# Expert blocks of a mixture-of-experts layer: which expert's blocks go to which of three weight places

## The diff under test

The experts are split into 0 to 5, 6 to 10 and 11 to 15. Where the blocks of each of the three groups fit into a place's run of blocks, the second and the third group's start is moved to the first block of the second and the third place, so that the left-over blocks come at the end of each place and count as blocks of the group's last expert. Where one does not fit (`fits` is 0), the starts stay as they were. The test and the shifts are computed on VectorE, in nine steps ahead of the rows and the table; two steps of the table are gone.

```diff
--- before.py
+++ after.py
@@ -40,6 +40,7 @@
 NE, FF = 16, 512
 LWC = float(np.exp(-0.5))
 NSLOT = 3
+LANES = (0, 6, 11)
 SLOT = 4096
 BLOCK = 32
 n_slots = 2 * T + NE * BLOCK
@@ -1567,7 +1568,7 @@
         m_sil, m_hid = region(3072, 256), region(3584, 256)
         m_squares = region(0, TT, D), region(14520, 2, D)
         m_ysh = region(4096, TT, D)
-        m_before, m_rc = region(8192, P), region(8320, 112)
+        m_before, m_rc, m_lanes = region(8192, P), region(8320, 112), region(8448, 24)
         m_rw, m_bias, m_logit_parts = region(16800, KD, 32), region(8544, NE), region(17056, T)
         m_t = region(8560, 1608)
         m_table = region(10168, 96).bitcast(mybir.dt.uint32)
@@ -1613,11 +1614,12 @@
             flat16 = [m_t[:, i * 64:i * 64 + 16 * nt].rearrange("p (t x) -> p t x", t=nt) for i in range(8)]
             gt = m_t[:, 512:512 + 64 * nt].rearrange("p (a i j) -> p a i j", i=4, j=4)
             eq = m_t[:, 768:768 + 64 * nt].rearrange("p (a i j) -> p a i j", i=4, j=4)
-            by_block = m_t[:, 512:512 + 768].rearrange("p (b e) -> p b e", b=48)
+            by_block = m_t[:, 512:512 + 48 * (NE - 1)].rearrange("p (b e) -> p b e", b=48)
             over = m_t[:, 512:512 + NE * (n // BLOCK - 1)].rearrange("p (e j) -> p e j", e=NE)
             tiny = m_t[:, 1280:1280 + 160].rearrange("p (i t g) -> p i t g", i=10, t=4)[:, :, 0:nt, :]
             expert_row = m_t[:, 1440:1440 + 64].rearrange("p (i e) -> p i e", i=4)
             block_row = m_t[:, 1504:1600].rearrange("p (i b) -> p i b", i=2)
+            lane_row = m_lanes
             sums, roots = m_t[:, 1600:1600 + nt], m_t[:, 1604:1604 + nt]
             aff, sel, rank, mask, weight, gates, slot1, late = range(8)
             lower, number, block_no = m_rc[:, 0:16].rearrange("p (i j) -> p i j", i=4), m_rc[:, 16:32], m_rc[:, 32:80]
@@ -1932,13 +1934,29 @@
                 dve.step(v.reciprocal(tiny[:, 3, :, 0:1], tiny[:, 2, :, 0:1]))
                 dve.step(vmul(flat16[gates], flat16[weight], tiny[:, 3, :, 0:1].to_broadcast([P, nt, NE])))
 
+            def spread_experts(start, upto):
+
+                v, one = nc.vector, nc.vector.scalar_tensor_tensor
+                second, third, last = start[:, LANES[1]:LANES[1] + 1], start[:, LANES[2]:LANES[2] + 1], upto[:, NE - 1:NE]
+                fits, used, late_used = lane_row[:, 0:1], lane_row[:, 1:2], lane_row[:, 2:3]
+                over0, shift2 = lane_row[:, 3:4], lane_row[:, 4:5]
+                dve.step(vsub(used, third, second))
+                dve.step(vsub(late_used, last, third))
+                dve.step(v.tensor_scalar(fits, second, float(in_place[0]), None, ALU.is_le))
+                dve.step(one(fits, used, float(in_place[1]), fits, ALU.is_le, ALU.mult))
+                dve.step(one(fits, late_used, float(in_place[2] - 1), fits, ALU.is_le, ALU.mult))
+                dve.step(one(over0, second, float(in_place[0]), fits, ALU.subtract, ALU.mult))
+                dve.step(one(shift2, third, float(in_place[0] + in_place[1]), fits, ALU.subtract, ALU.mult))
+                dve.step(v.tensor_scalar(start[:, LANES[1]:LANES[2]], start[:, LANES[1]:LANES[2]], over0, None, ALU.subtract))
+                dve.step(v.tensor_scalar(start[:, LANES[2]:NE], start[:, LANES[2]:NE], shift2, None, ALU.subtract))
+
             def route_slots():
 
                 v = nc.vector
                 pos = ps[7][:, 0:NE * nt].rearrange("p (t x) -> p t x", t=nt)
                 count = ps[7][:, 64:64 + NE]
                 dve.wait_ge(*at("positions"))
-                more, upto, start, end = (expert_row[:, i, :] for i in range(4))
+                more, upto, start, first_row = (expert_row[:, i, :] for i in range(4))
                 J = n // BLOCK - 1
                 dve.step(v.tensor_tensor(over, count.unsqueeze(2).to_broadcast([P, NE, J]),
                                          limits.unsqueeze(1).to_broadcast([P, NE, J]), ALU.is_gt))
@@ -1946,8 +1964,9 @@
                 dve.step(v.tensor_tensor_scan(upto, ones[:, 0:NE], more, 0.0, ALU.mult, ALU.add))
                 dve.step(vadd(upto, upto, number))
                 dve.step(vsub(start, upto, more))
-                dve.step(v.tensor_scalar(start, start, float(BLOCK), 1.0, ALU.mult, ALU.add))
-                dve.step(v.tensor_tensor(flat16[late], pos, start.unsqueeze(1).to_broadcast([P, nt, NE]), ALU.add), "positions used")
+                spread_experts(start, upto)
+                dve.step(v.tensor_scalar(first_row, start, float(BLOCK), 1.0, ALU.mult, ALU.add))
+                dve.step(v.tensor_tensor(flat16[late], pos, first_row.unsqueeze(1).to_broadcast([P, nt, NE]), ALU.add), "positions used")
                 dve.step(vmul(flat16[slot1], flat16[late], flat16[mask]))
                 a, s, b = slot_rows[:, :, 0:1], tiny[:, 9, :, 0:1], slot_rows[:, :, 1:2]
                 dve.step(v.tensor_reduce(a, flat16[slot1], AX.X, ALU.max))
@@ -1955,11 +1974,9 @@
                 dve.step(vsub(b, s, a))
                 dve.step(v.tensor_scalar(slots[:, 0:nt, :], slot_rows, -1.0, None, ALU.add), "slots")
 
-                used, expert, new = block_row[:, 0, :], block_row[:, 0, :], block_row[:, 1, :]
-                dve.step(v.tensor_scalar(end, upto, 1.0, None, ALU.add))
-                dve.step(v.tensor_scalar(used, block_no, upto[:, NE - 1:NE], None, ALU.min))
-                dve.step(v.tensor_tensor(by_block, used.unsqueeze(2).to_broadcast([P, 48, NE]),
-                                         end.unsqueeze(1).to_broadcast([P, 48, NE]), ALU.is_ge))
+                expert, new = block_row[:, 0, :], block_row[:, 1, :]
+                dve.step(v.tensor_tensor(by_block, block_no.unsqueeze(2).to_broadcast([P, 48, NE - 1]),
+                                         start[:, 1:NE].unsqueeze(1).to_broadcast([P, 48, NE - 1]), ALU.is_ge))
                 dve.step(v.tensor_reduce(expert, by_block, AX.X, ALU.add))
                 dve.step(v.tensor_tensor(new[:, 1:48], expert[:, 1:48], expert[:, 0:47], ALU.not_equal))
                 dve.step(v.memset(new[:, 0:1], 1.0))
```

## The computation

```python
D_MODEL, N_EXPERTS, N_GROUPS, TOP_K, EXPERT_FF = 1024, 16, 4, 2, 512
def swiglu(x, wg, wu, wd):
    return (jax.nn.silu(x @ wg) * (x @ wu)) @ wd

def moe(v, router_w, router_bias, w_gate, w_up, w_down, s_gate, s_up, s_down):
    ...
    aff = jax.nn.sigmoid((xt @ router_w).astype(F32))
    sel = (aff + router_bias).reshape(-1, N_GROUPS, EXPERTS_PER_GROUP)
    g_idx = jnp.argmax(jnp.sum(lax.top_k(sel, TOP_K)[0], axis=-1), axis=-1)
    in_group = jnp.take_along_axis(sel, g_idx[:, None, None], axis=1)[:, 0]
    _, local = lax.top_k(in_group, TOP_K)
    e_idx = g_idx[:, None] * EXPERTS_PER_GROUP + local
    ...
    out = swiglu(xt, s_gate, s_up, s_down)
    for e in range(N_EXPERTS):
        out = out + gates[:, e:e + 1] * swiglu(xt, w_gate[e], w_up[e], w_down[e])
    return out.reshape(B, T, D)
```

## The kernel as it stood

| what | us |
|---|---|
| median of 3 runs | 2374.63 (2372.46 to 2385.29) |
| span of the profiled execution | 2369.5 |
| PE busy in it | 1976.5 (83%) |
| DVE busy | 951.9 (40%) |
| ACT busy | 701.9 (30%) |
| PE line 1810 waiting for an expert's `w_up` | 94.6 |

### Profiler output for the unedited kernel

One profiled execution on the slowest core, in us unless ns is written; L12 is line 12 of the kernel. 1 busy time (PEld: TensorE's weight loads), 2 busy tenths in 40 slices (PEclk: granted clock), 3 DMA queues, 4 the chain that ended last, 5 costly groups with the idle time before them and its releaser, 6 DMA issues. The chain is left out here.

```text
span 2369.5 us, 58411 instructions
## 1 busy us (share of the span) xinstructions
PE 1976.5 (83%) x26021; PEld 1357.2 (57%) x26021; DVE 951.9 (40%) x1675; ACT 701.9 (30%) x1524; POOL 331.0 (14%) x211
## 2 busy tenths in 40 slices
PE   6999998998989788889396897678888887967775
PEld 3777765446744344445243783678888855634333
DVE  3184244783051111111434774666676552211112
ACT  3234543763230000000314223545544222000001
POOL 1443400003310000000110541311122000000000
PEclk8999998998989899989698997899999978988888
DMA  8544525004374897977520300000000025999984
GB/s 301 196 178 167 189 107 200 14 1 142 108 274 165 312 340 269 343 250 273 164 97 27 107 27 1 3 4 4 4 4 4 4 92 173 323 381 348 343 316 177
DMA packets 184017, 381.14 MB, mean 161 GB/s; under 512 B 14394, under 2 KB 43670, under 8 KB 183510
## 3 DMA queue, kind: packets, MB, share of 16 engines
q1 hardware_dynamic: 165216, 343.82, 40.7%
q10 hardware_dynamic: 15094, 20.99, 2.9%
q0 software_dynamic: 3456, 12.58, 1.4%
HBM read 634.54 MB, written 25.95 MB: 279 GB/s over the span
## 5 line engine op out<-in xcount | busy, mean ns | idle before, releaser
L1810 PE MATMUL banks<-arena 128*32 128x256 f32 x1696 | 234.1, 424 | 94.6 <-DMA arena<-in_exp_w_up_dram 94.6
L369 PE MATMUL banks<-parts 128*128 128x512 f32 (+1 forms) x1096 | 243.9, 375 | 22.1 <-DVE parts L383 11.3
L1811 PE MATMUL banks<-arena 128*32 128x256 f32 x1696 | 234.1, 424 | 0.0
L369 PEld LDWEIGHTS banks<-parts 128*128 128x128 f32 x1096 | 195.2, 193 | 59.4 <-DVE parts L383 11.5
L1810 PEld LDWEIGHTS banks<-arena 128*32 128x32 f32 x1696 | 105.5, 120 | 184.4 <-DMA arena<-in_exp_w_up_dram 102.9
L377 DVE TENSOR_TENSOR arena<-banks,arena 64x256 f32<-64x256 f32 (+3 forms) x128 | 65.5, 512 | 339.3 <-ACT arena L1876 244.5
L2559 PE MATMUL banks<-arena 64*64 64x64 f32 x4224 | 159.5, 225 | 49.5 <-DVE arena L380 19.2
L1876 ACT ACTIVATE arena<-banks 64x256 f32<-64x256 f32 x78 | 29.7, 381 | 573.3 <-PE banks L1811 573.3
L2559 PEld LDWEIGHTS banks<-arena 64*64 64x64 f32 x4224 | 148.2, 140 | 53.0 <-DVE arena L380 20.5
L2559 PE MATMUL banks<-ring 64*64 64x64 f32 x4224 | 159.2, 225 | 8.0 <-issue 7.8
L369 PE MATMUL banks<-arena,ring 128*128 128x256 f32 (+1 forms) x528 | 156.5, 459 | 8.5 <-PEq L316 8.5
(11 more groups left out here) (368 smaller groups left out, 3601.9 us busy)
## 6 DMA issues: line engine op xcount, KB each, us to landing
arena<-in_exp_w_gate_dram SPq DMA_DIRECT2D x106, 1024.0 KB
arena<-in_exp_w_up_dram SPq DMA_DIRECT2D x106, 1024.0 KB
arena<-in_exp_w_down_dram SPq DMA_DIRECT2D x53, 2048.0 KB
ring<-in_exp_w_gate_dram SPq DMA_DIRECT2D x50, 1024.0 KB
ring<-in_exp_w_up_dram SPq DMA_DIRECT2D x50, 1024.0 KB
ring<-in_exp_w_down_dram SPq DMA_DIRECT2D x25, 2048.0 KB
ring<-in_w_mod_dram SPq DMA_DIRECT2D x24, 2048.0 KB, 9.1
ring<-in_ab_w_in_dram SPq DMA_DIRECT2D x10, 2048.0 KB, 13.9
```

The source lines that it names most:

```text
L369: m = nc.tensor.matmul(o, a, b, start=first and n == 0, stop=last and n == len(pairs) - 1)
L1810: nc.tensor.matmul(o[r:r + BLOCK, 0:256], x, up[:, k, c], start=k == 0, stop=k == KD - 1)
L1811: m = nc.tensor.matmul(o[64 + r:64 + r + BLOCK, 0:256], x, gate[:, k, c], start=k == 0, stop=k == KD - 1)
```

## Timing with the edit

Change in run time: +1.5%.

| | before | changed |
|---|---|---|
| median, us | 2376.14 (2372.46 to 2385.29, 4 runs) | 2410.84 (2403.64 to 2415.00, 4 runs) |
| ratio, 95% interval | | 1.0146 (1.0118 to 1.0174) |
| span of the profiled execution, us | 2369.5 | 2412.5 |
| expert stage of layer 0, us | 346.0 | 364.1 |
| expert stage of layer 1, us | 277.7 | 298.0 |

The change makes the kernel 1.46% slower, about 35 us. A stage is counted here from the silu of its first block to that of its last (ScalarE, line 1876 before and 1878 after). The two stages are 18.1 and 20.3 us longer.

A forecast was written before the change was run, and what follows sets the result against it. It took layer 0 to wait some 55 us for weights and layer 1 to have a full queue at 372 GB/s; -22, +5 and +3 gave -14 us, taken as -18: 2357 us, range 2325 to 2384.

The forecast's parts named there:

- The groups fit into their places in layer 0: Layer 0's expert stage: experts 0 to 5 fill about 15 of 16 blocks; called likely but not sure.
- Two loads fewer in layer 0 and hardly one in layer 1: Expert stages: the old borders cost about two double loads in layer 0, hardly one in layer 1.
- Layer 0 gains 22 us: Layer 0's expert stage: two loads less, 34 us of transfers, with some 10 us given back: -22 us.
- Left-over blocks at the end of all places: After the last load: filler blocks give back some 10 us in layer 0 and lengthen layer 1's tail, +5 us.
- the landing at 2307 us: Layer 1's expert stage: the last load lands at 2307 us and the stage ends at 2343 us.
- Evener places prefetch better: Weight loads: evener places also prefetch better, so the sum of -14 us was taken as -18.
- Seven more VectorE steps: Ahead of the block table: seven more small steps at 0.20 us each, +3 us for both layers.
- The way to the other side: Layer 0 keeps its old order, layer 1's tail grows three blocks, +19 us, steps +3: 2397 us; slower overall: 0.12.

The follow-up runs named there:

- a run for layer 0 alone: Changed kernel with borders at experts 0-7, 8-12 and 13-15, layer 1 keeping its old order: 2380.63 us, ratio 1.0048 to the kernel before.
- the full change and layer 0 alone: The latter is the changed kernel with the new order in layer 0 only, layer 1 keeping the old: 2389.29 us, ratio 1.0054 to the kernel before.

## Review

### Why the prediction was wrong

The main cause of the measured outcome: the change made the expert loads due earlier and closer behind each other, and TensorE waits for them. (A step computes one block, in 5.97 us where nothing is awaited; the three places take turns; a stage is counted from the silu of its first block to that of its last.)

In layer 0 each load that is due within two steps of the one before it comes too late for its block and costs 5 to 13 us. There are nine such loads instead of six, and the stage went from 346.0 to 364.1 us. In layer 1 there are eleven instead of nine, and it went from 277.7 to 298.0 us. There the DMA engines are busy throughout (share 0.99 and 1.00 up to the last wait), and the trace divides the 20 us in two. One expert's load, which the old order needed only at the very last step and which cost that step nothing, now has to land ahead of the last wait: 84.87 MB instead of 78.56, in 256.4 us instead of 243.6. And the blocks computed behind that wait, with no load left to hide, take 43.4 us instead of 35.8.

The two stages' 38 us are the bulk of the 43 us between the two profiled spans and close to the 35 us between the medians. With the same places, but the left-over blocks laid between the experts so that the loads were spread again, the kernel took 2373.35 us, a ratio of 1.0001 to the kernel before. Without loads after the first three, both orders took 272.9 us in layer 0 and 182.4 us in layer 1. That the spacing and not only the left-over blocks costs was shown by a run for layer 0 alone; for layer 1 the division above is read from the traces.

Point by point:

- *The groups fit into their places in layer 0, experts 0 to 5 filling about 15 of 16 blocks.* Right that they fit, with more room than forecast: 12, 13 and 13 blocks for 16, 16 and 15. Queue q1 moved 6.29 MB less.
- *Two loads fewer in layer 0 and hardly one in layer 1.* It was one and none. Of the four borders between the old order's places only one fell inside an expert (13, in layer 0). The total of the queue was taken to allow 34.5 to 35.6 experts and the true sum is 17 + 16 = 33, because the other arrays take 343.8 - 33 x 6.29 = 136 MB of it and not 120 to 127.
- *Layer 0 gains 22 us, since each of two loads saved is worth its 17 us of transfers.* This is the step that failed: layer 0 became 18.1 us longer. (34 less 10 would be 24, not 22; the slip moves the sum by 2 us.) It took the stage for a full queue, in which time goes with volume. The queue was not full in layer 0 (DMA share 0.81 to 0.86 in the windows read; it was in layer 1, and there the time did go with the bytes that had to land ahead of the last wait), and a wait arises where two loads follow closely, not where the sum is large. The load that was saved belonged to the very last block, which waited 0 us before. With the old borders and only that double load taken away, the kernel was 0.48% slower (0.23 to 0.73%), since two other loads moved by three steps and seven instead of six stood close behind another.
- *Left-over blocks at the end of all places give some 10 us back in layer 0, and cost 5 us in layer 1.* The direction was right, and the tail of layer 1 nearly so in size: 43.4 instead of 35.8 us behind the last awaited load, 7.6 us more. But the stages lost 18.1 and 20.3 us in all. The prediction saw only the tail, blocks that are computed with the queue idle (some 60 us of it in layer 0). It also took the landing at 2307 us for the last load of layer 1; the trace shows one more expert landing behind it, until about 2341 us, and that load was the one that lost its cover. It did not ask where the loads go that no longer stand beside those blocks. In the old order the left-over blocks all lay in the third place, so that every third step from about step 17 on in layer 0, and from step 5 on in layer 1, needed no load and gave the other two places' loads time. In the new order all 16 loads of layer 0 are needed by step 35 and not by 46, those of layer 1 by step 24 and not by 30.
- *Evener places prefetch better, worth 4 us.* The steps at which the loads are due point the other way, though no run takes this term alone: places that each get a new expert every two or three blocks, in step with each other, ask for their loads together.
- *Seven more VectorE steps cost 3 us.* In the trace the table is done 1.3 us later in layer 0, but with the steps kept and the old order restored the kernel took 2372.05 us against 2371.82: nothing that can be measured.
- *The way to the other side, 2397 us.* It named layer 1's tail, which is part of it, at 7.6 us and not 19, but assumed that layer 0 would keep its old order; layer 0 took the new one and lost as well. Either stage's loss, 18 or 20 us, is by itself more than the 9 us that the upper end of the range, 2384 us, left above the kernel before.

The rows that bear on the added steps, on VectorE's timeline of the changed kernel in layer 0, are 0.15 to 0.23 us each; three of them:

```profile
696.59 0.15 DVE L1945 TENSOR_SCALAR arena<-arena 128x1 f32<-128x1 f32 x1
...
697.36 0.16 DVE L1949 SCALAR_TENSOR_TENSOR arena<-arena 128x1 f32<-128x1 f32 x1
697.56 0.23 DVE L1950 TENSOR_SCALAR arena<-arena 128x5 f32<-128x5 f32 x1
```

Left open: the stretch between the two expert stages took 936.8 to 945.8 us in the traces of the kernels with all loads, with the changed kernel at the upper end; no run here says why, and it was not pursued. Layer 1 was not run with the new order alone, nor with its left-over blocks kept in place and only the spacing changed; its 20 us come from the two traces and from the difference between the full change and layer 0 alone.

### What to carry to other kernels

Where weights are loaded on demand into a few rotating places, write down the steps at which each load is due and count those that follow another within the time of one load; where the queue has pauses, that list and not the number of bytes gives the waits. Where the queue is always busy, count the bytes that must land ahead of the last wait, and what is computed behind it. Padding blocks are cover for loads: behind the last load they hide nothing, laid between the loads they hide them. Before a load is counted as saved, look at whether its block waited at all.

### What the runs showed of the hardware

In the six traces of layer 0 with all loads (four tables, two of them traced twice), a load of one expert (6.29 MB) that stood four or more steps of 5.97 us behind the one before it cost its step at most 3.8 us, and one that stood at most two steps behind cost 5.5 to 13.3 us (43 close loads, 43 waits). In layer 1, where the DMA engines had no pause up to the last wait (share 0.99 and 1.00 in the two traces read for it), the line is less sharp: close loads cost 3.5 to 13.0 us, and loads three steps behind up to 6.7 us. Part of what a wait costs is the clock, since TensorE comes back at the lower of its two, 1.2 GHz against 2.4 GHz. On the chain of waits of the changed kernel, behind a wait for weights in layer 1, the groups of matmuls take 0.41 us at first and 0.21 us six groups later; six groups took 2.50 us (2155.63 to 2158.13) where six of 0.21 us take 1.26:

```profile
2154.97 0.63 PE banks L1812
2155.63 0.41 PE banks L1812
...
2158.13 0.21 PE banks L1812
```

The Trainium skill, page "TensorE: Matmul & The Clock Gate", Part 1, says that the array falls to half its rate when it has been idle and returns to the full one when it is busy. The trace agrees: 0.41 against 0.21 us, and a granted clock of 0.85 in the window with waits from 870 to 920 us against 1.00 from 1070 to 1120 us, where there are none.

The highest rate in the 3 us slices shown above, of both traces, was 415 GB/s. The Trainium skill, page "HBM Reference", Specifications, gives about 425 GB/s for a core that streams alone; the trace agrees in that these slices stay below it. Over whole windows of 50 us the stages had at most 385 GB/s.
